# Every second weight fetch of the two MLPs issued by GpSimd's DMA queue

## The diff under test

Units 61, 63, ... 153 (47 of the first MLP) and 197, 199, ... 281 (43 of the second) are issued by GpSimd, the first list behind the reciprocal root of the stage S_WO, the second behind all of GpSimd's other work. The two waits of a fetch are the same on both queues. The landings of GpSimd's units are counted in 13 semaphores of their own, and `landing(u)` gives semaphore and count to whoever waits for unit u.

```diff
--- before.py
+++ after.py
@@ -117,6 +117,7 @@
     WHOLE_UNITS = {U_KV + KV_ORDER.index(0), U_KV + KV_ORDER.index(WHOLE), U_POOL + WHOLE}
     WHOLE_UNITS |= {U_Q + DG * g + WHOLE for g in range(NKV)}
     WHOLE_UNITS |= {up_unit(layer, f, half) + WHOLE for layer in range(2) for f in range(FG) for half in range(2)}
+    POOL_LOADS = [list(range(U_MLP0 + 25, U_POOL - 14, 2)), list(range(U_MLP[1] + 25, UNITS, 2))]
     SPLIT_UNITS = [u for u in range(UNITS) if u not in WHOLE_UNITS]
     split_number = {u: i for i, u in enumerate(SPLIT_UNITS)}
     SPLIT_KC = UNIT_K * WHOLE
@@ -265,6 +266,7 @@
             return ctx.enter_context(nc.semaphore(name))
 
         unit_landed = [sem(f"unit_landed{s}") for s in range(LO_SLOTS)]
+        pool_landed = [sem(f"pool_landed{i}") for i in range(LO_SLOTS)]
         hi_split, lo_split, units_done = sem("hi_split"), sem("lo_split"), sem("units_done")
         flags_landed, folded, x_folded = sem("flags_landed"), sem("folded"), sem("x_folded")
         x_moved, ones_ready, ident_landed, ssq_picked = sem("x_moved"), sem("ones_ready"), sem("ident_landed"), sem("ssq_picked")
@@ -317,21 +319,41 @@
                     then(engine.tensor_tensor(r, t, r, ALU.mult))
             assert n[0] == (RSQRT_STEPS if engine is nc.vector else POOL_RSQRT_STEPS) + len(totals) - 1
 
+        by_pool = set(POOL_LOADS[0] + POOL_LOADS[1])
+
+        def landing(u):
+
+            earlier = range(u % LO_SLOTS, u + 1, LO_SLOTS)
+            return (pool_landed if u in by_pool else unit_landed)[u % LO_SLOTS], 16 * sum((v in by_pool) == (u in by_pool) for v in earlier)
+
+        w_stream, shared = {}, U_MLP[1]
+        last_down = 0
+        downs = {down_unit(1, f) + n for f in range(FG) for n in range(HG)}
+        for u in range(U_MLP[1], UNITS):
+            if u in downs:
+                w_stream[u] = w_last[last_down]
+                last_down += 1
+            else:
+                w_stream[u] = w_units[shared]
+                shared += 1
+
+        def load_unit(queue, u):
+
+            if u >= LO_SLOTS:
+                queue.wait_ge(units_done, u + 1 - LO_SLOTS)
+            if u >= DG + ON_THE_WAY:
+                queue.wait_ge(*landing(u - ON_THE_WAY))
+            src = w_units[U_KV + KV_ORDER[u]] if u < DG else w_units[u] if u < U_MLP[1] else w_stream[u]
+            queue.dma_start(raw[u % LO_SLOTS][:].rearrange("p k n -> p (k n)"), src).then_inc(landing(u)[0], 16)
+
         @block.sync
         def _(sp):
             def load(u):
-                if u >= LO_SLOTS:
-                    sp.wait_ge(units_done, u + 1 - LO_SLOTS)
                 if u == X_SLOTS[0]:
                     sp.wait_ge(x_moved, 1)
                     sp.wait_ge(scaled, WHOLE)
                     sp.wait_ge(h_whole_ready, 1)
-                if u >= DG + ON_THE_WAY:
-                    v = u - ON_THE_WAY
-                    sp.wait_ge(unit_landed[v % LO_SLOTS], 16 * (v // LO_SLOTS + 1))
-                src = w_units[U_KV + KV_ORDER[u]] if u < DG else w_units[u] if u < U_MLP[1] else w_stream[u]
-                sp.dma_start(raw[u % LO_SLOTS][:].rearrange("p k n -> p (k n)"), src).then_inc(unit_landed[u % LO_SLOTS], 16)
-
+                load_unit(sp, u)
 
             def load_bias(s, first, count):
 
@@ -344,24 +366,14 @@
                     src = bass.AP(tensor=bias_rows_dram, offset=(4 * s + j) * BIAS_ROW + 1, ap=[[1, WIN], [1, KEYS]])
                     sp.dma_start(bias[s % BIAS_SLOTS][0:WIN, j, :], src).then_inc(bias_landed[s % BIAS_SLOTS], 16)
 
-            w_stream, shared = {}, U_MLP[1]
-            last_down = 0
-            downs = {down_unit(1, f) + n for f in range(FG) for n in range(HG)}
-            for u in range(U_MLP[1], UNITS):
-                if u in downs:
-                    w_stream[u] = w_last[last_down]
-                    last_down += 1
-                else:
-                    w_stream[u] = w_units[shared]
-                    shared += 1
-
             sp.dma_start(cols[:], cols_in).then_inc(cols_landed, 16)
             for i, n in enumerate(KV_ORDER):
                 chunks = slice(4 * n, 4 * n + 4)
                 sp.dma_start(x_all[:, chunks, :].rearrange("p k t -> p (k t)"), x_in[:, chunks, :].rearrange("p k t -> p (k t)")).then_inc(x_landed[n], 16)
                 load(U_KV + i)
             for u in range(DG, UNITS):
-                load(u)
+                if u not in POOL_LOADS[0] + POOL_LOADS[1]:
+                    load(u)
                 if u in BIAS_AFTER:
                     load_bias(*BIAS_AFTER[u])
             for n in range(HG):
@@ -436,9 +448,14 @@
                 pool.wait_ge(means_ready, stage + 1)
                 mean_rsqrt(pool, nc.gpsimd, [], D, [], token_mean[0:t, 0, 0:1], token_mean[0:t, 1, 0:1], token_rstd[0:t, 0:1], rstd_ready,
                            rstd_steps(stage) - POOL_RSQRT_STEPS + 1)
+                if stage == S_WO:
+                    for u in POOL_LOADS[0]:
+                        load_unit(pool, u)
                 if stage == S_POOL:
 
                     nc.gpsimd.tensor_tensor(token_rstd[0:t, 0:1], token_rstd[0:t, 0:1], token_is_real, ALU.mult).then_inc(rstd_ready, 1)
+            for u in POOL_LOADS[1]:
+                load_unit(pool, u)
 
         @block.scalar
         def _(act):
@@ -446,7 +463,7 @@
                 if u >= UNITS or u in WHOLE_UNITS:
                     return
                 s = split_number[u]
-                act.wait_ge(unit_landed[u % LO_SLOTS], 16 * (u // LO_SLOTS + 1))
+                act.wait_ge(*landing(u))
                 if s >= HI_SLOTS:
                     act.wait_ge(units_done, SPLIT_UNITS[s - HI_SLOTS] + 1)
                 nc.scalar.copy(w_hi[:, s % HI_SLOTS], raw[u % LO_SLOTS][:]).then_inc(hi_split, 1)
@@ -905,7 +922,7 @@
 
             def multiply_whole(u, bank, act_whole, tokens, first, ended):
 
-                pe.wait_ge(unit_landed[u % LO_SLOTS], 16 * (u // LO_SLOTS + 1))
+                pe.wait_ge(*landing(u))
                 for k in range(UNIT_K):
                     last = nc.tensor.matmul(ps[0:tokens, bank, :], act_whole[:, k, 0:tokens], raw[u % LO_SLOTS][:, k, :], start=(first and k == 0),
                                             stop=(ended and k == UNIT_K - 1))
```

## The program it belongs to

```python
def conv_gated_mlp(h, w_up, conv_w, conv_b, w_down):          # w_up 2048 x 11264, w_down 5632 x 2048
    u = h @ w_up
    up = jnp.pad(u, ((0, 0), (CONV_WIDTH - 1, 0), (0, 0)))
    u = sum(conv_w[k] * up[:, k:k + S] for k in range(CONV_WIDTH)) + conv_b
    gate, val = jnp.split(u, 2, axis=-1)
    return (jax.nn.silu(gate) * val) @ w_down

def reference(x, ...):
    for i in range(DEPTH):                                    # DEPTH = 2
        h = rmsnorm(x, norm_mix[i])
        mix = sliding_window_attention(...) if i == 0 else multiscale_pool_mixer(...)
        x = x + mix
        x = x + conv_gated_mlp(rmsnorm(x, norm_ffn[i]), w_up[i], conv_w[i], conv_b[i], w_down[i])
    return x
```

## The kernel as it stood

| | before |
|---|---|
| time, median of 3 runs | 919.22 us (917.89 to 925.2) |
| time of the profiled execution | 922.74 us |
| its span, slowest core (core 6) | 921.0 us |
| spans of the 8 cores | 911.1 to 921.0 us |
| TensorE busy | 897.3 us (97%) |
| VectorE, ScalarE, GpSimd busy | 690.6, 589.3, 103.3 us |
| DMA queue q1 (SyncE's), packets, MB, share of 16 engines | 44752, 300.04, 97.0% |
| DMA queue q0 (GpSimd's) | 400, 0.69, 0.3% |
| HBM read | 300.41 MB, 327 GB/s over the span |

### Its profile

One profiled execution on the slowest core, in us unless ns is written; L12 is line 12 of the kernel. 1 busy time (PEld: TensorE's weight loads), 2 busy tenths in 40 slices (PEclk: granted clock), 3 DMA queues, 4 the chain that ended last, 5 costly groups with the idle time before them and its releaser, 6 DMA issues.

```text
span 921.0 us, 10014 instructions; the slowest of 8 cores (911.1 to 921.0 us)
## 1 busy us (share of the span) xinstructions
PE 897.3 (97%) x3654; PEld 534.4 (58%) x3654; DVE 690.6 (75%) x826; ACT 589.3 (64%) x663; POOL 103.3 (11%) x154
## 2 busy tenths in 40 slices
PE   8999989999999999999999999799999999999996
PEld 5655656655556566566566566555555555555545
DVE  3768888768777877877877798458778787777776
ACT  3646667666666666666766777356667676666565
POOL 3164340330000000000000004430000000000000
PEclk9888878899999999999999999799999999999999
DMA  8999998999999999999999999999999999999994
GB/s 269 326 309 312 299 312 290 323 303 346 344 346 329 339 338 345 331 330 346 345 328 340 345 343 328 340 344 347 333 337 342 338 342 338 336 340 345 340 342 158
DMA packets 45201, 301.37 MB, mean 327 GB/s; under 512 B 5403, under 2 KB 8391, under 8 KB 9056
## 3 DMA queue, kind: packets, MB, share of 16 engines
q1 hardware_dynamic: 44752, 300.04, 97.0%
q0 software_dynamic: 400, 0.69, 0.3%
HBM read 300.41 MB, written 0.30 MB: 327 GB/s over the span
## 4 chain that ended last, share of the span: by engine, by line
PE 73%; DMA 20%; DVE 2%; POOL 2%; ACT 1%; SPq 1%; issue 1%; ACTq 0%
PE ps L920 18%; PE ps L921 17%; PE ps L922 17%; DMA raw<-in_w_units 16%; PE ps L910 15%; DMA raw<-in_w_last 3%; DVE w_lo L651 1%; PE ps L930 1%; DMA bias<-bias_rows_dram 1%; PE ps L931 1%; PE ps L1099 1%; ACT w_hi L452 1%; PE ps L1142 1%; POOL token_rstd L307 0%; SPq L333 0%
## 5 line engine op out<-in xcount | busy, mean ns | idle before, releaser
L651 DVE TENSOR_TENSOR w_lo<-raw,w_hi 128x2048 fp32r<-128x2048 f32 x231 | 530.9, 2311 | 85.4 <-ACT w_hi L452 82.4
L452 ACT CAST w_hi<-raw 128x2048 fp32r<-128x2048 f32 x231 | 437.3, 1903 | 71.0 <-PE ps L922 36.3
L920 PE MATMUL ps<-w_hi,h_win 128*84 128x512 f32 (+2 forms) x596 | 251.5, 422 | 1.5 <-DVE w_lo L651 1.5
L921 PE MATMUL ps<-w_lo,h_win 128*84 128x512 f32 (+2 forms) x596 | 238.2, 400 | 0.0
L922 PE MATMUL ps<-w_hi,h_win 128*84 128x512 f32 (+2 forms) x596 | 237.8, 399 | 0.0
L910 PE MATMUL ps<-raw,h_whole 128*84 128x512 f32 (+2 forms) x400 | 183.8, 603 | 0.0
L920 PEld LDWEIGHTS ps<-w_hi,h_win 128*84 128x84 f32 (+2 forms) x596 | 88.3, 148 | 56.9 <-issue 8.3
L921 PEld LDWEIGHTS ps<-w_lo,h_win 128*84 128x84 f32 (+2 forms) x596 | 88.2, 148 | 53.3 <-issue 8.8
L922 PEld LDWEIGHTS ps<-w_hi,h_win 128*84 128x84 f32 (+2 forms) x596 | 88.0, 148 | 52.3 <-issue 0.8
L910 PEld LDWEIGHTS ps<-raw,h_whole 128*84 128x84 f32 (+2 forms) x400 | 58.9, 149 | 94.6 <-issue 87.1
L920 PE MATMUL ps<-w_hi,g_hl 128*82 128x512 f32 x176 | 72.7, 413 | 0.3 <-DVE w_lo L651 0.3
(11 more groups left out here) (145 smaller groups left out, 653.2 us busy)
## 6 DMA issues: line engine op xcount, KB each, us to landing
raw<-in_w_units SPq DMA_DIRECT2D x260, 1024.0 KB, 9.2
raw<-in_w_last SPq DMA_DIRECT2D x22, 1024.0 KB, 9.3
bias<-bias_rows_dram SPq DMA_DIRECT2D x32, 69.6 KB
x_all<-in_x SPq DMA_DIRECT2D x4, 424.0 KB, 11.6
taps<-in_taps POOLq DMA_DIRECT2D x1, 352.0 KB, 4.7
out<-x_half SPq DMA_DIRECT2D x2, 128.0 KB, 1.7
pool_maps<-in_pool_maps POOLq DMA_DIRECT2D x1, 84.6 KB, 8.1
key_mask<-in_key_mask POOLq DMA_DIRECT2D x1, 69.6 KB, 7.0
```

The lines of the kernel that those rows point to most:

```text
L452: nc.scalar.copy(w_hi[:, s % HI_SLOTS], raw[u % LO_SLOTS][:]).then_inc(hi_split, 1)
L651: nc.vector.tensor_tensor(w_lo[u % LO_SLOTS][:], raw[u % LO_SLOTS][:], w_hi[:, s % HI_SLOTS].bitcast(F32), ALU.subtract).then_inc(lo_split, 1)
L920: nc.tensor.matmul(o, hi, w_hi[:, hi_at, k, :], start=(first and k == 0), stop=False)
L921: nc.tensor.matmul(o, hi, w_lo[lo_at][:, k, :], start=False, stop=False)
```

## Timing with the edit

The edit cost 0.65% of the run time.

The changed kernel takes 925.97 us, the kernel before 920.34 us (medians of 16 runs each): the ratio is 1.0065, with a 95% interval of 1.0051 to 1.0079. It is slower by 0.65%, clear of noise and small.

The account below looks back on a forecast made before the run. It took TensorE and the weight stream, both full, as nearly equal limits. With nothing gained and under a microsecond added at the end, 919 + 1 = 920 us; it predicted 920.5 us, range 913 to 937.

Parts of the forecast that it names:

- TensorE and the stream both run without a gap, and a faster issue buys nothing: Both MLPs: TensorE and DMA engines full; even a faster stream could regain only 6.1 us of TensorE waits, 0.7%.
- The GpSimd issue of 0.6 us is harmless: Both MLPs: 90 issues, 54 us on GpSimd, idle in both stretches; two other units in flight keep DMA engines busy.
- The two queues share the engines and neighbours land closer together, under a microsecond at the end: At the end: last but one unit lands some 1.5 us later, pushing the last unit's cast and subtraction under a microsecond.
- The stream's rate stays: Both MLPs: stream full at 339 and 340 GB/s, no byte removed, three fetches always in flight; no loss in the sum.
- The slowest core stands for the kernel: Whole kernel: no separate step; the forecast gave no size for differences between cores.
- The strongest way to the other side: Second MLP: software queue moves units less well, 0.5 us lost on each of 43, adding 21 us, 941 us; slower chance 0.31.

## Afterwards

### Why the prediction was nearly right, and where its sum failed

The change lets two DMA queues take turns unit by unit: every second 1 MiB weight fetch (a unit) of units 61 to 153, in the first MLP, and of 197 to 281, in the second, is issued by GpSimd's software queue, the others by SyncE's. The prediction was 920.5 us, no change within 1%, range 913 to 937 us; measured were 925.97 us, 0.65% slower than 920.34 us. The class and the range hold, the size does not: a sum of +1 us stands against +5.6 us. That the loss stayed within 1% was luck as far as the stream goes, whose loss of rate the reasoning put at nothing.

**The main cause** is the alternation, not the software queue: while neighbouring units come by different queues the stream of weights moves fewer bytes. On one chip the mean span of the cores was 924.5 us for the kernel before (17 executions), 925.6 us with every fetch of both stretches given to GpSimd (10), and 929.1 us with every second one of the first MLP alone (9). With alternation left only in the first MLP the mean rate of the eight cores was 331.1 GB/s there and 335.3 GB/s in the second; left only in the second MLP it was 335.9 and 331.1 GB/s; the kernel before had 336.5 and 335.8 GB/s on the chip of the latter run, and the chips of the two runs take 931.6 and 931.1 us for it. The kernel has little reserve for that: a version without any arithmetic, three arrangements of queues in turn, still took 888.53 us where the kernel before took 919 us.

In the measured pair itself the changed kernel loses 3.8 us from unit 60 on, by the mean of the cores: 1.4 us in the first MLP, 0.7 us in the second, 0.6 us between them where nothing alternates, and 1.1 us behind the last landing. The last part goes with uneven landings: it came to 0.5 to 1.1 us wherever the second MLP alternated to its end, and to 0.1 us or less where its landings were even.

Point by point:

- *TensorE and the stream both run without a gap, and a faster issue buys nothing.* Right. SyncE still waits 689.0 us for landings in the changed kernel (618.0 us before), and nothing got faster.
- *The GpSimd issue of 0.6 us is harmless.* Right, measured at 530 ns. GpSimd also starts an issue later than SyncE does, 0.54 us instead of 0.06 us after the landing that it waits for (medians). With all 178 fetches of the two stretches issued by GpSimd, one queue at a time, both came twice as often, and the ratio to the kernel before was 1.0004 (0.9971 to 1.0038). So late issues are not the cause.
- *The two queues share the engines and neighbours land closer together, under a microsecond at the end.* Right in kind, a little small. The spread (standard deviation) of the gaps between landings in the second MLP rose from 0.40 to 1.02 us, and from the last landing to the end 11.9 us pass instead of 10.8 us on the mean core, 13.3 us on the slowest. The Trainium skill, page "DMA: Bandwidth & Descriptors", section "SWDGE vs HWDGE vs iDMA", says that software and hardware queues feed different internal queues of a DMA engine, which serves them in turn. The widened spread agrees with it.
- *The stream's rate stays.* This is the step that failed; it stood in the sum as nothing. The last unit landed 2.3 us later on the mean core (907.8 instead of 905.5 us), and on a chip on which the kernel before takes 931 us the 93 units from 60 to 153 took 294.2 us instead of 290.2 us. "Share 1.00" hid it: the share counts the time that packets take, and longer packets fill it as well (8 KB packets took 392 ns instead of 388 ns there, at 225 to 510 us). With the arithmetic removed the alternating phases had the longest packets in both runs (398 to 390 ns, 388 to 383 and 385 ns).
- *The slowest core stands for the kernel.* The prediction followed one core. The two profiled executions differ by 3.4 us in the mean span and by 2.4 us in the slowest core's, the medians of the time by 5.6 us. Part of this lies in the profiled execution of the kernel before: two of its cores landed unit 60, where nothing is changed yet, 5.4 us behind the other six, and against those six the changed kernel's mean span is 4.6 us longer. Whether alternation also drives the cores apart is not shown: on the average the slowest stood 5.1 us above the mean in the changed kernel, and in the kernel before, on two chips of 931 us, 3.8, 3.7 and in a second set of four executions 5.1 us.
- *The strongest way to the other side.* The direction came true, the mechanism did not: it blamed the software queue's units, and they cost next to nothing while they had the engines to themselves (ratio 1.0004).

The same page of the Trainium skill, section "Issuing engines are not separate DMA queues", says that DMAs of all issuing engines run on the same 16 engines and that spreading them saves only the time to initiate them. By that rule this change gains nothing, and the measured ratio of 1.0065 agrees; the loss comes on top of it.

What stays open: why packets are longer when two queues alternate, whether the stream alone always loses, and how much the second MLP adds and why. Alone it cost 3.8 us of the mean span and the first alone 4.6 us, but both together 5.7 us (two executions). The landings of units 196 to 281 took 267.7 us when the second MLP alone alternated, but 265.5 us when both did, the same as in the kernel before on that chip. Without arithmetic the alternating phases were 2.4% longer than SyncE's on one chip and equal on another. Turns of eight units lost less (mean span 926.2 us against 924.5 us; ratio 1.0026, 0.9988 to 1.0065), which fits the cause but doesn't prove it. That uneven landings cost only at the end is refuted: with alternation in the first MLP alone, and even landings afterwards, the mean span was 4.6 us above the kernel before on the same chip.

### What to carry to other kernels

When a stream of large transfers already keeps the DMA engines full, a second queue has nothing to give and can take up to a per cent or so of rate (here 0.5 to 1.6%) and the even landings; hand it work only where issuing is what waits. Where a stream sets the end, a prefetch lead hides a lost microsecond only for a while, so measure GB/s over the stretch that was changed, on all cores, rather than engine idle time or DMA share. And test a queue by giving it all of the work as well as half: that told the queue from the alternation.

### What the runs showed of the hardware

- A 1 MiB fetch issued by GpSimd, 530 ns to issue, was as good as SyncE's at 328 ns inside the kernel (ratio 1.0004, 0.9971 to 1.0038), even though fewer than three fetches had been issued and not landed for 17 to 20% of the time instead of 2 to 5%.
- 8 KB packets took 309 ns in the median and 385 ns in the mean in the kernel before, with every core near 338 GB/s from 225 us on; one in twenty took 746 ns or more. This long tail lifts the mean, which goes with the rate, above the usual packet.
- Chips differ by more than the change did: the kernel before took 920 us on one and 931 us on two others.
